# The three norms of an eight-core transformer block: means by halves, gate rows and a table load in another order

**Profiler page.** How to read it: one execution, slowest core, us unless ns; L and a number is a source line. 1 busy time by engine, 2 the same in 40 slices (tenths; PEclk the granted TensorE clock), 3 DMA queues, 4 the chain that set the end, 5 groups by cost and what they waited for, 6 DMA issues and landing times.

```text
span 561.0 us, 7067 instructions; the slowest of 8 cores (557.1 to 561.0 us)
## 1 busy us (share of the span) xinstructions
PE 548.0 (98%) x2892; PEld 415.3 (74%) x2892; DVE 331.8 (59%) x522; ACT 180.0 (32%) x281; POOL 28.3 (5%) x52
## 2 busy tenths in 40 slices
PE   7999999999999999999999999999999999999994
PEld 5888888888888888888888888899958745543342
DVE  3899895898576686667668667476562640320003
ACT  4333631123223122322312243227633765211001
POOL 0211000000000000000000000004240000000000
PEclk9999999999999999999999999999999999999999
DMA  8999979386878789386564869756699999999992
GB/s 239 329 333 321 327 233 312 136 251 200 231 221 251 234 238 293 105 244 202 153 228 140 234 169 289 217 140 175 217 300 335 277 310 339 334 337 336 333 329 85
DMA packets 27971, 139.93 MB, mean 249 GB/s; under 512 B 3361, under 2 KB 4001, under 8 KB 18082
## 3 DMA queue, kind: packets, MB, share of 16 engines
q1 hardware_dynamic: 27504, 139.21, 78.9%
q10 hardware_dynamic: 434, 0.26, 0.2%
HBM read 139.19 MB, written 0.26 MB: 249 GB/s over the span
## 4 chain that ended last, share of the span: by engine, by line
PE 82%; issue 12%; DMA 2%; DVE 1%; ACT 1%; SPq 0%; POOLq 0%; POOL 0%; DVEq 0%
PE bank L1307 35%; PE bank L1326 18%; PE bank L1384 7%; PE bank L1497 5%; PE bank L1462 5%; PE bank L1490 3%; DMA ada_ring<-in_w_ada 2%; PE bank L1344 2%; PE bank L1547 1%; PE bank L1512 1%; PE bank L1588 1%; PE bank L1429 1%; PE bank L1642 1%; PE bank L1625 1%; DVE f_lo_dn_last L378 0%
## 5 line engine op out<-in xcount | busy, mean ns | idle before, releaser
L1307 PE MATMUL bank<-u_hi,f_hi_gu 128*128 128x512 f32 x288 | 112.0, 389 | 0.0
L1307 PE MATMUL bank<-u_hi,f_lo_gu 128*128 128x512 f32 x288 | 112.0, 389 | 0.0
L1307 PE MATMUL bank<-u_lo,f_hi_gu 128*128 128x512 f32 x288 | 112.0, 389 | 0.0
L987 DVE SCALAR_TENSOR_TENSOR hT<-bank,gate,hT 128x512 f32<-128x512 f32 x80 | 57.4, 746 | 20.5 <-PE bank L1326 20.5
L1307 PEld LDWEIGHTS bank<-u_hi,f_hi_gu 128*128 128x128 f32 x288 | 54.1, 188 | 11.3
L1307 PEld LDWEIGHTS bank<-u_lo,f_hi_gu 128*128 128x128 f32 x288 | 54.1, 188 | 11.3
L1307 PEld LDWEIGHTS bank<-u_hi,f_lo_gu 128*128 128x128 f32 x288 | 54.1, 188 | 11.1
L1497 PE MATMUL bank<-stream_slot,u_own 128*64 128x512 f32 (+1 forms) x288 | 61.0, 572 | 0.4 <-DVE u_own L1274 0.3
L1326 PE MATMUL bank<-f_hid_hi,f_hi_dn 128*128 128x512 f32 x144 | 56.1, 390 | 0.1
L1326 PE MATMUL bank<-f_hid_lo,f_hi_dn 128*128 128x512 f32 x144 | 56.0, 389 | 0.0
L1326 PE MATMUL bank<-f_hid_hi,f_lo_dn 128*128 128x512 f32 x144 | 56.0, 389 | 0.0
(11 more groups left out here) (270 smaller groups left out, 779.5 us busy)
## 6 DMA issues: line engine op xcount, KB each, us to landing
stream_slot<-in_stream SPq DMA_DIRECT2D x57, 1024.0 KB, 15.2
ada_ring<-in_w_ada SPq DMA_DIRECT2D x36, 512.0 KB, 11.7
ada_extra<-in_w_ada SPq DMA_DIRECT2D x36, 512.0 KB, 13.3
f_raw_gu<-in_gu SPq DMA_DIRECT2D x18, 1024.0 KB, 8.1
f_raw_dn<-in_dn SPq DMA_DIRECT2D x18, 512.0 KB, 6.4
f_raw_first<-in_gu_first SPq DMA_DIRECT2D x8, 512.0 KB, 16.7
hT<-in_xT SPq DMA_DIRECT2D x3, 512.0 KB, 6.6
k_w_raw<-in_wk SPq DMA_DIRECT2D x1, 1536.0 KB, 11.5
```

Of the source, the lines that this page charges most:

```text
L987: V.scalar_tensor_tensor(k.hT[:, m], bank[4 + m % 4][:, :], k.gate[:, 0, m:m + 1], k.hT[:, m], ALU.mult, ALU.add).then_inc(s_bank, 1)
L1307: mm = M(out, w, x, start=(kt == 0 and j == 0), stop=(kt == DT - 1 and j == 2))
```

**Old kernel.**

| | before |
|---|---|
| time, median of 3 runs | 561.97 us (560.85 to 622.17) |
| time of the profiled execution | 562.87 us |
| its span (slowest core, core 2) | 561.0 us |
| spans of the eight cores | 557.1 to 561.0 us |
| granted clock of TensorE, mean over the span of core 2 | 0.998 |
| TensorE matmuls busy | 548.0 us (98%) |
| VectorE busy | 331.8 us (59%) |
| ScalarE busy | 180.0 us (32%) |
| GpSimd busy | 28.3 us (5%) |
| DMA, mean over the span | 249 GB/s |

**Reference program.**

```python
def rms_norm(x, g):
    y = x * rsqrt(mean(x * x, axis=-1, keepdims=True) + 1e-6)
    return y * g

def modulate(h, g, shift, scale):
    return rms_norm(h, g) * (1.0 + scale) + shift

mod = silu(c) @ w_ada + b_ada                       # 1024 -> 9 x 1024
sh1, sc1, gt1, sh2, sc2, gt2, sh3, sc3, gt3 = split(mod, 9)
h = x                                               # 512 tokens x 1024
h = h + 0.5 * gt1 * swiglu(modulate(h, g_ffn1, sh1, sc1), w1_gate, w1_up, w1_down)   # hidden 2816
h = h + gt2 * hybrid_mixer(modulate(h, g_mix, sh2, sc2), ...)
h = h + 0.5 * gt3 * swiglu(modulate(h, g_ffn2, sh3, sc3), w2_gate, w2_up, w2_down)
out = rms_norm(h, g_final)
```

**Modification.** At the first norm, VectorE adds seven squares instead of eight, and TensorE adds the eighth tile in its sums, which now start with it; the mean and the power are taken by halves of 256 tokens. The first multiply of w_ada (now the scale) stands ahead of the means on VectorE, the gain of tile 0 is finished before the second multiply. The keep-busy matmuls are fewer, and all read ones instead of the identity. The small vectors and the identity come in one transfer, on the queue of SyncE between the input and w_ada; the first slice of weights comes in two halves. At the second norm, first half, VectorE adds the eighth square, and TensorE sums one addend. At the own norm the rows of the gate are projected ahead of the sums, and the table of silu is loaded behind the scaled rows.

```diff
-ADA_ORDER = [c * DT + t for t in range(DT) for c in (0, 1)] + list(range(2 * DT, 9 * DT))
+ADA_ORDER = [c * DT + t for t in range(DT) for c in (1, 0)] + list(range(2 * DT, 9 * DT))
 ADA_RING = 4
...
 SLICES = 5
-WARM = (2, 9, 2)
-WARM_STEPS = {2: 6, 4: 4, 6: 2}
+WARM = (2, 3, 1, 1)
+WARM_STEPS = {2: 3, 4: 2}
 WARM_ONES = 7
...
     if t >= 4:
-        act.wait_ge(s.s_sum, half * (DT - 2) + max(1, t - 4))
-    elif half and t < 3:
+        act.wait_ge(s.s_sum, half * (DT - 1) + max(1, t - 4))
+    elif half:
         act.wait_ge(s.s_sum, t + 4)
-    elif half:
-        act.wait_ge(s.s_sqmm, 1)
     k.nc.scalar.activation(s.sq[:, t % 4], k.hT[:, t, tokens_of(half)], ACT.Square).then_inc(s.s_sq, 1)
...
     if t > 1 or half:
-        eng.wait_ge(s.s_sum, half * (DT - 2) + t - 1)
+        eng.wait_ge(s.s_sum, half * (DT - 1) + t - 1)
     cols = tokens_of(half)
...
     cols, h = tokens_of(half), half or 0
-    for first, squares in ((True, s.sum[:, cols]), (False, s.sq[:, (DT - 1) % 4])):
+    for first, squares in ((True, s.sum[:, cols]), (False, s.sq[:, (DT - 1) % 4]))[:1 + h]:
         if first:
-            pe.wait_ge(s.s_sum, (h + 1) * (DT - 2))
+            pe.wait_ge(s.s_sum, DT - 1 + h * (DT - 2))
         else:
...
             mm = k.nc.tensor.matmul(s.ss[h][:, q:q + 1], squares[:, q * P:(q + 1) * P], k.ones[:, :],
-                                    start=(first and q == 0), stop=not first, skip_group_check=True)
+                                    start=(first and q == 0), stop=(not h or not first), skip_group_check=True)
     mm.then_inc(s.s_sqmm, 1)
...
         s_y1, s_uh1, s_ul1 = (S(f"n1_{x}") for x in ("y", "uh", "ul"))
-        s_slice_in = [S(f"first_in{j}") for j in range(SLICES)]
+        s_slice_in, s_slice_rest = [S(f"first_in{j}") for j in range(SLICES)], S("first_in0_second_half")
         s_slice_hi, s_slice_lo, s_step = S("first_hi"), S("first_lo"), S("first_step")
-        bank_ss1, bank_bc1 = bank[7], (bank[6], bank[5])
+        bank_ss1, bank_bc1 = (bank[7], bank[4]), (bank[6], bank[5])
         s_mod1, s_mod = S("mod1_ready"), S("mod_ready")
...
                         sp.wait_ge(s_step, kt - SLICES + 1)
+                    if kt == 0:
+                        for h, landed in enumerate((s_slice_in[0], s_slice_rest)):
+                            cols = slice(h * FIRST_W // 2, (h + 1) * FIRST_W // 2)
+                            sp.dma_start(k.first[0][:, 0, f_halves[h]].rearrange("p f c n -> p (f c n)"),
+                                         a.gu_first[0][:, cols]).then_inc(landed, 16)
+                        return
                     sp.dma_start(k.first[0][:, kt % SLICES].rearrange("p f c n -> p (f c n)"), a.gu_first[kt])\
...
                     elif g == 0:
-                        sp.wait_ge(s_ss1, 1)
+                        sp.wait_ge(s_ss1, 2)
                     elif g == 1:
...
                     sp.dma_start(k.hT[:, first:end], block).then_inc(s_x[part], 16)
+                sp.dma_start(k.vec_id[:, :], a.vec_id).then_inc(s_vec, 16)
                 for kt in range(DT):
...
                 G.tensor_tensor(k.warm_power[:, :], k.ones[:, :], k.minus_half[:, 0:1], ALU.pow)
-                norm_power(k, pool, k.mean[:, :], k.rstd[:, :], s_chain1, 1, s_rstd1)
+                for half in range(2):
+                    cols = slice(half * HT // P, (half + 1) * HT // P)
+                    norm_power(k, pool, k.mean[:, cols], k.rstd[:, cols], s_chain1, half + 1, s_rstd1)
                 s_mod_part = S("mod_part")
...
                 c_silu(1)
-                act.dma_start(k.vec[:, :], a.vec).then_inc(s_c_vec, 16)
                 for t in range(2, DT):
...
                     first_high(0, tokens_of(h), h + 1)
+                act.wait_ge(s_slice_rest, 16)
                 slice_hi(0, f_halves[1])
...
                 own_squares(0)
-                A.activation(k.warm[:, :], k.ones[:, :], ACT.Silu)
                 act.wait_ge(s_own_rstd, 1)
...
                     .then_inc(s_own_n, 1)
+                A.activation(k.warm[:, :], k.ones[:, :], ACT.Silu)
                 act.wait_ge(s_own_rows, 4)
...
                                            ALU.mult, ALU.add).then_inc(s_bank, 1)
-                for t in range(1, DT):
+                for t in range(1, DT - 1):
                     dve.wait_ge(s_sq1, t + 1)
...
                         .then_inc(s_sum1, 1)
-                dve.wait_ge(s_ss1, 1)
-                norm_mean(k, bank_ss1[:, 0:QT], k.mean[:, :], s_chain1)
+                dve.wait_ge(s_vec, 16)
+                V.scalar_tensor_tensor(k.gain[:, 0], k.vec[:, DT:2 * DT], 1.0, k.vec[:, V_G:V_G + DT], ALU.add, ALU.mult)\
+                    .then_inc(s_mod1, 1)
                 dve.wait_ge(s_csil, 2)
                 ada(0)
+                for half in range(2):
+                    cols = slice(half * HT // P, (half + 1) * HT // P)
+                    dve.wait_ge(s_ss1, half + 1)
+                    norm_mean(k, bank_ss1[half][:, cols], k.mean[:, cols], s_chain1)
+                dve.wait_ge(s_mod1, 1)
+                dve.wait_ge(s_ada_used, 1)
+                V.scalar_tensor_tensor(k.gain[:, 0, 0:1], k.mod_raw[:, DT:DT + 1], k.vec[:, V_G:V_G + 1], k.gain[:, 0, 0:1],
+                                       ALU.mult, ALU.add).then_inc(s_mod1, 1)
                 ada(1)
-                dve.wait_ge(s_c_vec, 32)
-                V.scalar_tensor_tensor(k.gain[:, 0], k.vec[:, DT:2 * DT], 1.0, k.vec[:, V_G:V_G + DT], ALU.add, ALU.mult)\
-                    .then_inc(s_mod1, 1)
-                dve.wait_ge(s_mod1, 1)
-                mod1(0)
+                dve.wait_ge(s_ada_used, 2)
+                V.tensor_tensor(k.mod[:, 0:1], k.mod_raw[:, 0:1], k.vec[:, 0:1], ALU.add).then_inc(s_mod1, 1)
                 first_y(0)
...
                 add_last(1, 0)
+                norm_sum(k, n2, dve, V, DT - 1, 0)
                 add_last(1, 1)
...
                 pe.wait_ge(s_ones, 3)
-                pe.wait_ge(s_c_vec, 16)
+                pe.wait_ge(s_c_in, 16)
                 for h in range(2):
...
                         .then_inc(s_c_spread, 1)
-                for _ in range(WARM_ONES):
-                    M(bank[3][:, 0:P], k.ones[:, :].to_broadcast([P, P]), k.ones[:, :].to_broadcast([P, P]), start=True,
-                      stop=True)
-                pe.wait_ge(s_idf, 16)
-
                 def keep_busy(n):
                     for _ in range(n):
-                        M(bank[3][:, 0:P], k.idF[:, :], k.idF[:, :], start=True, stop=True)
-                keep_busy(WARM[0])
+                        M(bank[3][:, 0:P], k.ones[:, :].to_broadcast([P, P]), k.ones[:, :].to_broadcast([P, P]), start=True,
+                          stop=True)
+                keep_busy(WARM_ONES + WARM[0])
                 for added, n in WARM_STEPS.items():
...
                     keep_busy(n)
-                pe.wait_ge(s_sum1, DT - 1)
+                for part, squares in enumerate((k.sq1[:, (DT - 1) % 4], k.sum1[:, :])):
+                    if part == 0:
+                        pe.wait_ge(s_sq1, DT)
+                    else:
+                        pe.wait_ge(s_sum1, DT - 2)
+                    for q in range(QT):
+                        mm = M(bank_ss1[q // 2][:, q:q + 1], squares[:, q * P:(q + 1) * P], k.ones[:, :],
+                               start=(part == 0 and q % 2 == 0), stop=(part == 1), skip_group_check=True)
+                        if part and q % 2:
+                            mm.then_inc(s_ss1, 1)
+                keep_busy(WARM[1])
+                pe.wait_ge(s_vec, 16)
                 for q in range(QT):
-                    mm = M(bank_ss1[:, q:q + 1], k.sum1[:, q * P:(q + 1) * P], k.ones[:, :], start=True, stop=True,
-                           skip_group_check=True)
-                mm.then_inc(s_ss1, 1)
-                keep_busy(WARM[1])
-                pe.wait_ge(s_rstd1, 1)
-                for q in range(QT):
+                    if q == QT // 2:
+                        keep_busy(WARM[2])
+                    if q % 2 == 0:
+                        pe.wait_ge(s_rstd1, q // 2 + 1)
                     mm = M(bank_bc1[q // 2][:, q * P:(q + 1) * P], k.rstd[:, q:q + 1].to_broadcast([P, P]), k.idF[:, :],
...
                         mm.then_inc(s_bc1, 1)
-                keep_busy(WARM[2])
+                keep_busy(WARM[3])
                 pe.wait_ge(s_csil, 2)
...
                 pe.wait_ge(s_nsink, 3)
+                own_rows(bank[3], lambda t: wide(k.gate[:, 2, t:t + 1]))
                 own_sums(0)
-                own_rows(bank[3], lambda t: wide(k.gate[:, 2, t:t + 1]))
                 own_rows(bank[7], lambda t: wide(k.vec[:, V_G + 3 * DT + t:V_G + 3 * DT + t + 1]))
```

More of the change, by code:

```diff
@@ L161, in allocate @@
     k.ul = at("u_lo", [P, DT, T], F32R, 32)
-    k.vec = at("vec", [P, V_END], F32, 48)
-    k.mod_raw = at("mod_raw", [P, 72], F32, 48.5)
-    k.mod = at("mod", [P, 72], F32, 48.875)
```

(60 more changed lines are left out.)

**Estimate beforehand.** TensorE, busy 98% of the span, was taken as the bound, so only its waits could gain. Terms of -0.3, -0.3 to 0 and -0.1 to -0.4 us, about -0.8 from 561.97, were given as 560.9 us; range 559.2 to 563.2.

**After the run.** About level: a run takes 0.33% more time than it did.

The changed kernel is slower by a third of a per cent: 563.1 us at the median beside 561.59 us, ratio 1.0033 with a 95% interval of 1.0022 to 1.0044. The forecast was a faster kernel. The profiled execution took 565.53 us; its slowest core is core 4.

What follows compares the result with a forecast made beforehand.

Steps and rivals of the forecast that it cites:

- the clock as an unlikely rival: First norm: fewer keep-busy matmuls idle TensorE, its clock falls, first products take twice as long: 565 us; no chance given.
- The start: First norm: two of three small operations before y move ahead of the second w_ada multiply, about 0.3 us off.
- The mean by halves: First norm's mean taken by halves: little to win, since the w_ada landing ends last; no size given.
- The second norm: One addend per sum leaves TensorE: 0.3 us at most off, which the later VectorE add may take back.
- The own norm: Gate rows earlier, silu table later: some 0.4 us off, mostly turned into longer waiting for stream data near the end.

**Why the prediction was wrong.**

**The main cause.** The changed kernel issues three keep-busy matmuls in place of nine behind the first norm's sums, and five in place of twelve between VectorE's additions. TensorE's granted clock then falls from 1.00 to 0.50 around or behind the sums. In the profiled execution it fell on seven of eight cores. On five of them it was back by 21.5 us, and the stage of the first products took at most 1.1 us longer than before; on the two others it was still 0.50 from 20 to 25 us, while the first products ran, and these are the two slowest cores. Thinning these matmuls alone, with nothing else changed, made the kernel before slower by 0.40% (0.24 to 0.56%), against 0.33% for the whole change. The changed kernel with nine again behind the sums had a ratio of 1.0009 (0.9996 to 1.0023).

**The step that failed: the clock as an unlikely rival.** The prediction forecast 1.1 us less than 561.97 us, and the time went the other way, by 1.8 us. It had named the fall of the clock as a rival, priced it at 3 to 4 us, and put it at nothing in the sum. The price was right on a core whose fall reaches the products: on core 5 it took 48.2 us from the first product to the start of the next stage (19.5 to 67.7 us), where it had taken 44.7 us; on core 4, 47.7 instead of 44.7 us. What was missing is the count. The time is that of the slowest of eight cores. Of 136 core spans of the changed kernel 26 had a mean clock under 0.9915, with a median of 560.9 us beside 557.2 us for the 48 with 0.9965 and more; before, in 17 executions too, none of 136 was under 0.9965. One core in five is hit so hard, yet 14 of 17 executions had at least one such core, and in 13 it was the slowest. So the median slowest core went from 559.4 to 560.9 us. The Trainium skill, page "TensorE: Matmul & The Clock Gate", section "What's actually happening", says that an idle TensorE falls back to 1.2 GHz, and that the same kernel shows another number of slow matmuls from run to run. With the second the traces agree, also from core to core: within one execution core 6 kept 1.00 in 14 to 20 us while core 4 had 0.75 there and 0.50 in 20 to 25 us. With the first they agree only in part: core 5 had waited 1.66 us before its clock fell, but core 4 was busy for 2.00 of 2.00 us from 12 to 14 and from 14 to 16 us, and its clock fell at 17.0 us with no wait over 0.1 us in the 13 us before. The rival's way to the fall, a longer idle stretch behind the sums, is therefore not the only one.

**What the clock does not explain.** The slowest span grew by 1.5 us and the time by 1.8 us. The rest lies outside the spans: the time is 1.8 to 1.9 us over the longest span in the kernel before, also with thinner keep-busy matmuls or with the changes to the second and the own norm alone, and 2.1 to 2.2 us in the changed kernel, also with its keep-busy matmuls put back. So it goes with another part of the new start; which one stays open.

**The sum.** The terms were 0.3 us at the start, 0 to 0.3 us at the second norm and 0.1 to 0.4 us at the own norm, together 0.4 to 1.0 us. The prediction made about 0.8 us of them; from 561.97 us that gives 561.2 us, and not the 560.9 us forecast.

**The start: 0.3 us expected, more earned, half of it lost to another wait.** The prediction held that the landing of w_ada sets the second multiply's start and would come no earlier, from core 2 of the kernel before, where that multiply waited 0.29 us for its data. On six of the eight cores of the same execution the second multiply began 1.15 us behind the first, right behind it: VectorE's order held it. In the changed kernel the second multiply starts at 15.75 us on average over the eight cores, and the first half of y at 17.3 us; before it was 16.7 and 18.5 us, and 16.6 and 18.4 us in a run with the changes to the two later norms alone, whose start is the old one. The first product gained half of that, 19.1 instead of 19.7 us (19.6 in that run). The other half went to a wait that the prediction did not look at: the first slice of weights is made ready at 17.6 us on average, hardly earlier than before (17.9 us; 17.4 us in that run), and on cores 4, 5 and 7 it now comes behind the first half of y. On core 4 y's first half was done at 18.04 us, the slice landed at 19.38 us, and the first product started at 20.55 us, no earlier than before (20.40 us). Less still reaches the end of the stage. Core 6 kept its clock and started its products 1.0 us earlier (19.8 to 18.8), but its next stage began 0.3 us earlier (64.4 to 64.1). Cores with a mean clock of 0.9965 and more ended 1.1 us earlier than before at the median (557.2 beside 558.3 us); some of that may be selection, as a core with an early start has less time to idle. The gain did not reach the slowest core.

**The mean by halves: little to win, it said.** GpSimd's power took 1.96 us for all four columns; the two halves took 1.4 to 2.3 us together over the eight cores, so the first broadcast comes earlier and the second on most cores no earlier, counted from the power's start. The halves also split one idle stretch into two. The split is not needed for the loss, as the kernel before lost 0.40% without it, and with all keep-busy matmuls in place it cost the spans nothing (0.1 us, -0.2 to 0.3). Whether it adds to the loss of the changed kernel was not separated.

**The second norm: 0 to 0.3 us, perhaps taken back.** It was: the start of the last down projection to the start of the keys took 12.8 us before and 12.9 us after on core 2. Four records left TensorE and a wait of 0.24 us came.

**The own norm: 0.4 us, most of it swallowed by the stream.** The size held: from VectorE's first product of this norm to its first own column, 4.85 us became 4.46 us on core 0. Swallowed it was on core 0, whose last wait for weights grew from 0.53 to 0.93 us. On cores that don't wait there it arrives: with the second norm's and the own norm's parts alone, undisturbed cores were 0.3 us shorter (0.15 to 0.55).

The range of 559.2 to 563.2 us held the 563.1 us by luck: at its edge, on the other side of the time before, and for the reason that the sum had left out.

**What to carry to other kernels.**

Matmuls that nobody reads can be load-bearing: before thinning them, read the granted clock by stretches for every core, not the mean of the slowest core of one execution. When work ahead of a wait is made faster and what ends the wait is not, the idle stretch grows, as on core 5, whose sums ended 1.1 us earlier while TensorE then waited 1.66 us for the power; the filler has to grow with it. But filler stands in the queue: at the lower clock nine matmuls took 3.88 in place of 2.25 us and held up the broadcast behind them. When one input of a product is made earlier, look at when the other one lands. With the time set by the slowest of eight cores, an event that hits one core in five decides nearly every run, so a rival of "some cores, now and then" belongs into the sum.

**What the hardware showed that was not expected.**

A wait of 1.66 us was followed by a fall of the clock to 0.50 on core 5, but a wait of 1.10 us on core 6 of the same execution was not. On core 4 the clock fell at 17.0 us though TensorE had no wait over 0.1 us in the 13 us before; what it did last was sixteen records of 128x1 sums, six of keep-busy matmuls and a broadcast. On core 0 it fell at 14.7 us, right behind the sums, with 0.49 us as its longest wait since 2.6 us. The length of one gap therefore does not tell whether the clock falls, and neither does the busy share. What held the clock was the full number of keep-busy matmuls: of the kernel before no mean clock of 136 cores was under 0.9965, with a clock of 1.00 from 14 to 30 us on all eight cores of the profiled execution, and of the changed kernel with the full set none of 38.
